# A hybrid attention layer: where the dense values' low halves, a memset, a probability buffer and x's last additions stand

### Which function is being tuned?

```python
h = rms_norm(x, ln_g)                                   # x: (1024, 1024)
qa, ka, va, ga, qb, kb, vb, gb = split(h @ w_in)        # w_in: (1024, 3328)
ya = mixture_of_dilations(norm(qa), norm(ka), va, bias) # 8 dilated heads with a relative bias
yb = gqa_dense(rope(norm(qb)), rope(norm(kb)), vb)      # 8 dense query heads, 2 key/value heads
y = concat([ya * silu(ga), yb * silu(gb)])
x = x + y @ w_out
x = x + (p @ w_ple) * sigmoid(x @ w_pgate)
```

### Which lines change?

- The low halves of the dense values (`vb_low`) leave VectorE's projection steps and are computed in two halves during the last values' projection, before the second and third `largest`.
- The zeroing of the values' last tile moves from VectorE to GpSimd. GpSimd then begins its splits when all keys and queries have their low halves (`item_lo`), and no longer when the dense values have theirs (`vb_lo`).
- The first of the three buffers for dilated probabilities is `x_n2`, no longer a part of `probs`; so the first dilated `largest` waits for no transposes, and the second waits for those of unit 6 where it waited for those of unit 7.
- `PAIRS` is 21, so `LATE` goes from 30 to 28. `add_x(0)` stands ahead of slice 27 (before: 28), `add_x(1)` and the low half of the transposed new x ahead of slice 28 (before: 29 and 30); ScalarE's copy of the transposed new x also ahead of slice 28 (before: 30). TensorE does both groups of `transpose_xnew` before the second embedding product.

```diff
--- before.py
+++ after.py
@@ -131,7 +131,7 @@
 
 
 
-LATE = 30
+LATE = PAIRS + 7
 
 
 def in_pair(n):
@@ -271,11 +271,11 @@
             sq = alloc(st, "sq", [P, 2, 512])
             rope_tmp = alloc(st, "rope_tmp", [P, 2, 512])
         with ExitStack() as st:
-            probs = alloc(st, "probs", [P, max(2 * SEQ, 3 * PAD_A)])
+            probs = alloc(st, "probs", [P, 2 * SEQ])
         with ExitStack() as st:
             alloc(st, "probs_0", [P, SEQ])
             va_end = alloc(st, "VA_last", [HD, 512])
-        alloc(ctx, "place5", [P, max(2 * SEQ, 3 * PAD_A)])
+        alloc(ctx, "place5", [P, 2 * SEQ])
 
         with ExitStack() as st:
             tab_k = alloc(st, "tab_k", [P, 4, MT, HD // 2])
@@ -514,19 +514,22 @@
         def tiles_of(u):
             return TILES_A if u >= NB else MT
 
+        def dilated_probs(j):
+
+            return (x_n2, probs[:, 0:SEQ], probs[:, SEQ:2 * SEQ])[j][:, 0:PAD_A]
+
         def padded_of(u):
 
             if u < NB:
                 return probs[:, u % 2 * SEQ:u % 2 * SEQ + SEQ]
-            at = (u - NB) % 3 * PAD_A
-            return probs[:, at:at + PAD_A]
+            return dilated_probs((u - NB) % 3)
 
         def probs_of(u):
             return padded_of(u)[:, 0:keys_of(u)]
 
         def probs_before(u):
 
-            return u - 2 if u < NB + 2 else u - 3
+            return u - 2 if u < NB else u - 3
 
         def s_banks(u):
             b = 6 if u % 2 == 0 else 0
@@ -656,9 +659,11 @@
 
             def zero_pad(j):
 
-                if j < 2:
-                    gp.wait_ge(t_ready, 2 * (NB - 2 + j) + 2)
-                gp.memset(probs[:, j * PAD_A + KEYS_A:(j + 1) * PAD_A], 0.0).then_inc(pad_zero, 1)
+                if j:
+                    gp.wait_ge(t_ready, 2 * (NB - 3 + j) + 2)
+                else:
+                    gp.wait_ge(vb_lo, MT)
+                gp.memset(dilated_probs(j)[:, KEYS_A:PAD_A], 0.0).then_inc(pad_zero, 1)
 
             def split_slice(s):
                 slice_in(gp, s)
@@ -702,22 +707,25 @@
                 if by_pool(s):
                     split_slice(s)
 
-            gp.wait_ge(vb_lo, MT)
+            gp.wait_ge(item_t, N_ITEMS)
+            gp.memset(VAT[HD:, LAST_M].bitcast(F32), 0.0).then_inc(va_zero, 1)
+            gp.wait_ge(va_zero, 1)
+            gp.wait_ge(item_lo, N_ITEMS)
             for s in range(S_OUT, S_OUT + EARLY):
                 split_slice(s)
             for u in range(UNITS):
                 if u == NB - 1:
-                    zero_pad(0)
+                    zero_pad(1)
                 if u >= 2:
                     ot_add(u - 2)
                 if u % 4 == 3 and u >= 7:
                     gate_heads(u // 4 - 1)
                 if u == NB - 1:
-                    zero_pad(1)
+                    zero_pad(2)
                 if u % 4 == 3 and u < UNITS - 1:
                     divide_gate(u // 4)
                 if u == 0:
-                    zero_pad(2)
+                    zero_pad(0)
                 if u == 8:
                     split_p()
                 if u in SPLIT_AT:
@@ -1091,8 +1099,8 @@
                     kv = ps[:, b, :].rearrange("p (t c) -> p t c", t=2)
                     dv.tensor_copy(rawV[:, 2 * b:2 * b + 2, :], kv[:, :, NKV * HD:]).then_inc(v_raw, 1)
 
-            def vb_low():
-                for m in range(MT):
+            def vb_low(tiles):
+                for m in tiles:
                     dv.wait_ge(vb_hi, m + 1)
                     src = rawV[:, m, :].rearrange("p (h d) -> p h d", d=HD)
                     dv.scalar_tensor_tensor(out=VB[:, m, :, HD:], in0=src, scalar=rstd[:, m:m + 1],
@@ -1141,18 +1149,12 @@
                     strip_sum(STRIP_STEPS[step])
                 if step == KT - 1:
                     item_sums(7)
-                if step == KT + 3:
-                    vb_low()
                 if step == 0:
                     row_stats(*STATS[step])
                     bias_table()
                     tables()
                 if item_at(step) is not None and step != KT - 1:
                     item_low(item_at(step))
-                if step == KT + 5:
-
-                    dv.wait_ge(item_t, N_ITEMS)
-                    dv.memset(VAT[HD:, LAST_M].bitcast(F32), 0.0).then_inc(va_zero, 1)
                 if step in STATS and step:
                     row_stats(*STATS[step])
                 if step == KT:
@@ -1180,7 +1182,8 @@
                     dv.tensor_reduce(negmax[:, u:u + 1], s_banks(u), AX.X, ALU.min).then_inc(max_done, 1)
                     return
                 dv.wait_ge(u_in[h % BIASES], 16 * len(STRIP_RUNS) * (h // BIASES + 1))
-                dv.wait_ge(t_ready, 2 * probs_before(u) + 2)
+                if u > NB:
+                    dv.wait_ge(t_ready, 2 * probs_before(u) + 2)
                 row = U[:, h % BIASES, :]
                 bias = bass.AP(row.tensor, row.offset + KEYS_A - 1, [row.ap[0], [-1, KEYS_A]])
                 dv.tensor_tensor_reduce(out=probs_of(u), in0=s_banks(u)[:, 0:KEYS_A], in1=bias,
@@ -1214,8 +1217,10 @@
                 if m == 1:
                     largest(0)
                 if m == 3:
+                    vb_low(range(MT // 2))
                     largest(1)
                 if m == TILES_A - 1:
+                    vb_low(range(MT // 2, MT))
                     largest(2)
                     pt_low(0, 0)
                     pt_low(0, 1)
@@ -1252,11 +1257,10 @@
             for q in range(PAIRS, NS - S_OUT):
                 if q == PAIRS + 3:
                     yt_low(2)
-                if q == LATE - 2:
+                if q == LATE - 1:
                     add_x(0)
-                if q == LATE - 1:
+                if q == LATE:
                     add_x(1)
-                if q == LATE:
                     xn_low()
                 lo_slice(S_OUT + q)
             for i, (c, c0, c1, _) in enumerate(PARTS):
@@ -1420,7 +1424,7 @@
             def transpose_probs(u):
                 pe.wait_ge(exp_done, u + 1)
                 if u >= NB:
-                    pe.wait_ge(pad_zero, min(u - NB + 2, 3))
+                    pe.wait_ge(pad_zero, min(u - NB + 1, 3))
                 for b in range(2):
                     if u >= 1:
                         pe.wait_ge(pt_lo, 2 * (u - 1) + b + 1)
@@ -1548,9 +1552,10 @@
             pe.wait_ge(p_split, 1)
             pe.wait_ge(ot_out, UNITS)
             pe.wait_ge(y_read, UNITS // 4)
+            embed(0)
             for c in range(2):
-                embed(c)
                 transpose_xnew(c)
+            embed(1)
             for n, (c, c0, c1, _) in enumerate(PARTS):
                 for k in range(KT):
                     s = S_GATE + KT * c + k
```

### Where does the old version spend its time?

The page is one execution under the profiler, slowest core; times in us unless marked ns, Lnnn a source line. Parts: engine busy times, 40 slices in busy tenths (PEclk is TensorE's granted clock), DMA queues, the critical chain, the costliest instruction groups (busy, mean ns, idle before and its releaser), DMA issues.

```text
span 197.4 us, 3132 instructions; the slowest of 8 cores (196.1 to 197.4 us)
## 1 busy us (share of the span) xinstructions
PE 191.4 (97%) x1067; PEld 160.1 (81%) x1067; DVE 152.4 (77%) x272; ACT 133.0 (67%) x251; POOL 67.6 (34%) x94
## 2 busy tenths in 40 slices
PE   7999999999999999999999999999999999998992
PEld 3588888888998889987788877899988989876892
DVE  5468878811999899899899977898878974587841
ACT  4467656602978897896799525698978985555810
POOL 0000000042525520000000199999997996410000
PEclk9999999999999999999999999999999999999999
DMA  6999999999999999937211710279888814689011
GB/s 154 245 297 345 321 315 332 246 225 225 296 301 312 284 323 259 203 86 124 90 53 53 175 42 2 76 184 142 181 155 262 157 34 114 169 177 305 36 53 53
DMA packets 22527, 36.54 MB, mean 185 GB/s; under 512 B 2208, under 2 KB 9120, under 8 KB 22512
## 3 DMA queue, kind: packets, MB, share of 16 engines
q1 hardware_dynamic: 21360, 32.16, 61.5%
q10 hardware_dynamic: 1152, 4.19, 7.3%
HBM read 35.78 MB, written 0.57 MB: 184 GB/s over the span
## 4 chain that ended last, share of the span: by engine, by line
PE 59%; DVE 23%; POOL 6%; ACT 4%; DMA 4%; issue 3%; ACTq 0%; POOLq 0%; DVEq 0%
PE ps L1271 12%; PE ps L1273 12%; PE ps L1272 12%; PE ps L1430 4%; PE ps L1446 4%; DVE KTA L1069 4%; DVE w_low L962 4%; PE ps L1318 4%; DMA w_loaded<-w_pgate_d 4%; PE ps L1333 4%; PE ps L1398 2%; PE ps L1399 2%; ACT w_high L735 2%; DVE KTB L1069 1%; ACT KTA L804 1%
## 5 line engine op out<-in xcount | busy, mean ns | idle before, releaser
L1271 PE MATMUL ps<-w_high,hT 128*128 128x512 f32 (+1 forms) x166 | 59.5, 359 | 0.0
L1273 PE MATMUL ps<-w_low,hT 128*128 128x512 f32 (+1 forms) x166 | 58.3, 351 | 0.0
L1272 PE MATMUL ps<-w_high,hT 128*128 128x512 f32 (+1 forms) x166 | 58.3, 351 | 0.0
L962 DVE TENSOR_TENSOR w_low<-w_loaded,w_high 128x512 fp32r<-128x512 f32 x57 | 37.5, 698 | 10.6 <-ACT w_high L735 10.4
L735 ACT ACTIVATE w_high<-w_loaded 128x512 fp32r<-128x512 f32 x57 | 33.9, 624 | 14.8 <-PE ps L1273 5.8
L1271 PEld LDWEIGHTS ps<-w_high,hT 128*128 128x128 f32 x166 | 31.2, 188 | 5.0 <-issue 0.5
L1273 PEld LDWEIGHTS ps<-w_low,hT 128*128 128x128 f32 x166 | 31.2, 188 | 4.6
L1272 PEld LDWEIGHTS ps<-w_high,hT 128*128 128x128 f32 x166 | 31.3, 188 | 4.2
L666 POOL CAST w_high<-w_loaded 128x512 fp32r<-128x512 f32 (+1 forms) x17 | 9.0, 527 | 56.5 <-PE ps L1273 48.7
L667 POOL TENSOR_TENSOR w_low<-w_loaded,w_high 128x512 fp32r<-128x512 f32 (+1 forms) x17 | 21.3, 1251 | 1.4
L1193 DVE TENSOR_TENSOR PT<-ps,PT 128x512 fp32r<-128x512 f32 (+1 forms) x32 | 18.4, 617 | 3.7 <-ACT PT L902 3.7
(11 more groups left out here) (202 smaller groups left out, 374.4 us busy)
## 6 DMA issues: line engine op xcount, KB each, us to landing
w_loaded<-stream_d SPq DMA_DIRECT2D x48, 256.0 KB, 10.9
x_rows<-x_rows_d ACTq DMA_DIRECT2D x8, 512.0 KB, 8.6
hT_loaded<-stream_d SPq DMA_DIRECT2D x7, 512.0 KB, 11.9
w_loaded<-w_out_d SPq DMA_DIRECT2D x13, 256.0 KB, 3.9
w_loaded<-w_pgate_d SPq DMA_DIRECT2D x13, 256.0 KB, 5.4
U<-strip_scratch SPq DMA_DIRECT2D x8, 216.0 KB, 7.1
w_loaded<-stream_d SPq DMA_DIRECT2D x8, 128.0 KB, 11.6
U<-strip_scratch SPq DMA_DIRECT2D x8, 128.0 KB, 7.5
```

The costliest lines, as they stand in the source:

```text
L962: dv.tensor_tensor(low(s), loaded(s), high(s).bitcast(F32), ALU.subtract).then_inc(w_lo_dve, 1)
L1271: pe.matmul(dst, lhs[0], rhs[0], start=first, stop=False, skip_group_check=skip)
L1272: pe.matmul(dst, lhs[1], rhs[0], start=False, stop=False, skip_group_check=skip)
L1273: return pe.matmul(dst, lhs[0], rhs[1], start=False, stop=last, skip_group_check=skip)
```

### How fast was the old version?

| | |
|---|---|
| time, median of 3 runs | 198.52 us (198.44 to 198.82) |
| span of the profiled execution, slowest core | 197.4 us (cores 196.1 to 197.4) |
| median span of the dies | 196.9 and 196.3 us |
| granted TensorE clock | 1.00 (core 0: 0.996) |
| TensorE busy | 191.4 us, 97% |
| VectorE busy | 152.4 us, 77% |
| ScalarE busy | 133.0 us, 67% |
| GpSimd busy | 67.6 us, 34% |

### What did the forecast say?

TensorE was taken to bound the kernel, with short waits for other engines costing time. 198.52 us + 0.75 (GpSimd's later start) - 0.93 (tail) = 198.3 us, range 197.4 to 199.1; earlier gains were swallowed.

### What happened to the run time?

Run time went up by 1.6%.

| | before | changed |
|---|---|---|
| time, median | 198.52 us | 202.1 us |
| ratio to before | | 1.0161 (95% interval 1.0138 to 1.0185) |
| span of the profiled execution, slowest core | 197.4 us | 199.6 us |
| spans of the eight cores | 196.1 to 197.4 us | 198.3 to 199.6 us |
| granted TensorE clock by core | 1.00 (core 0: 0.996) | 1.000 on cores 1, 2 and 7; 0.991 on the other five |

A forecast was written before the change was run, and what follows sets the result against it.

The forecast's parts named there:

- the forecast +0.75 us: GpSimd's splits start 1.9 us later; 0.8 us is left at 149, so TensorE's start at its OT addition, 161.9, moves 0.75 later.
- its other side: GpSimd's delay also stalls the first OT transposes near 136 us; a second stall or late slice gives 199.2 us; slower: 0.19.
- the forecast -0.93 us: First embedding product to first gate product: 4.5 us holding 3.6 us of work; xnT copies hide behind the second embedding, saving 0.9.
- The gap before the first scores: At about 115 us the dense keys' last subtractions end at about 114.4, not 115.31, removing a TensorE gap of about 0.3 us.
- the free buffer: Near 145 to 148 us the free first buffer of dilated probabilities gains TensorE 0.2 to 0.5 us, swallowed by the later wait.

### Why was the prediction wrong?

**The main cause.** The change moves eight small subtractions of VectorE, both of whose tensor operands lie in SBUF, from a moment when GpSimd stands idle to one when GpSimd is splitting weight slices. There they go from 0.35 us each to 0.69 to 1.45 us, 7.42 us in all for 2.19 us before. They stand in VectorE's order ahead of the row extremes and ahead of the low halves of the probabilities, so TensorE waits 0.48 us before the transposes of attention unit 0 and 2.48 us before those of unit 1. With the low halves and GpSimd's start put back in the changed kernel, and all else left changed, the time is 0.9982 of before, where the changed kernel on the same chip is at 1.0200. With GpSimd paused around the subtractions, in the same place, they take 0.34 us each, and both waits are gone.

**The step that failed: moving the subtractions was taken as free.** The prediction counted what their absence gives at the old place, and what waits for them there, but had no term for what they cost at the new place. A sum by old durations (2.19 us) would have shown little: the place has room for 1.13 us twice, as the run with the paused GpSimd shows. The duration itself changed, and the trace of before held two hints. The eight instructions ran only while GpSimd was waiting for them. And where another VectorE instruction with two tensor operands in SBUF did meet GpSimd's splits, GpSimd's cast took 1.07 us, where most take 0.61:

```profile
118.00 0.92 DVE L1171 SCALAR_TENSOR_TENSOR VA<-VA_last,small,VA 64x512 fp32r<-64x512 f32 x1 [0.79 <-ACT VA L883]
118.33 1.07 POOL L666 CAST w_low<-w_loaded 128x512 fp32r<-128x512 f32 x1
```

The page "SBUF — State Buffer" of the Trainium skill (section "🔬 SBUF: two separate sides") describes a port pair that a VectorE operation with two SBUF inputs and a GpSimd operation that reads SBUF share as an exclusive lock for the whole of an instruction. The trace of the changed kernel agrees: one subtraction gets through for each GpSimd instruction (3.91 us for four, against 3.91 us from the first's start at 119.61 to the fourth's end at 123.52 on GpSimd), while VectorE's subtraction with one operand in PSUM keeps its 0.73 to 0.75 us beside the same GpSimd work.

**How it adds up.** On core 2, which keeps its clock, TensorE loses 0.64 us before unit 0 (start to start 126.26 - 125.39, less 0.23) and 2.65 us before unit 1 (131.43 - 128.55, less 0.23): 3.3 us. Short waits of the kernel before that are gone in the changed one give back 1.3 us: 0.28 before the first scores, 0.72 around the transposes of units 7 and 8, 0.29 at the OT transpose at 161.94. That leaves 2.0 us, and the first embedding matmul of core 2 moves from 177.82 to 179.82. On the three cores that keep their clock that matmul moves by 2.0 to 2.4 us, on the five that are granted a lower clock behind the hole by 2.9 to 3.4 us. From the transposes of unit 1 to that matmul the five take 49.9 to 50.2 us and the three 48.4 us, so the lower clock goes with 1.5 to 1.8 us; part of that is offset, since the first scores of the five come 0.4 to 0.9 us earlier than before and those of the three within 0.3 us of it. The slowest core's span in the two profiled executions grows by 2.2 us only (197.4 to 199.6), since the slowest core of before, core 2, had a slow tail that the change removes, while the time of those executions grows by some 3 us. What makes up the rest is not shown.

**GpSimd's later start, the forecast +0.75 us: it came, but its cost did not.** The prediction had GpSimd begin its splits at about 114.4 and still be late for an addition of OT near 162 us. GpSimd does start them at 114.59 on core 2, for 112.53 before. But the bigger wait for VectorE puts TensorE so far back that GpSimd in turn waits for others: it idles 0.75 us before 140.13 on core 2 and 1.93 us before 141.27 on core 0, and TensorE waits for no addition of OT. Where the move of the low halves was made alone, and VectorE was held up little, TensorE did wait for GpSimd: 1.51 us at 144.09, at the first OT transpose, which the prediction named as its other side. The later start is only part of that wait: GpSimd also took 1.5 us more than before from its first split to that addition, which the prediction did not foresee. The whole was then 1.0129 of the time before.

**The tail, the forecast -0.93 us: right on the core that was read, absent on the others and not seen in the time.** The prediction took the whole stretch beyond its work as saved. Core 2, the slowest of the profiled execution, took 4.51 us from the first embedding matmul to the first gate matmul, since a late slice held up x's second addition (ScalarE waited 1.77 us for its transfer). Six other cores took 3.57 to 3.72 us and one 4.09; the new order takes 3.65 us on every core. So the change saves 0.86 us on one core, 0.43 on another and 0.07 on a third, and costs 0.1 us or less on five. Even with core 2's tail mended, core 0's span of 196.7 us would have been the longest, so an estimate from these spans gives at most 0.7 us (197.4 - 196.7). On another chip, with a lower clock, the tail's change alone measured 1.0004 of the time before (0.9977 to 1.0030), where the forecast gain would be 0.9953.

**What was right.** The gap before the first scores is gone (on core 0 they start at 114.71, 0.24 us behind the start of the matmul before them), and VectorE's wait of 1.20 us before its first dilated pass falls to 0.18 us with the free buffer. Once the low halves are back, the free buffer, the memset on GpSimd and the new tail together leave 0.9982 (0.9958 to 1.0005): at most a small gain.

### What carries over to other kernels?

Before moving a VectorE instruction with two SBUF operands, look at what GpSimd does at the new time, not only at whether VectorE has room: a long GpSimd instruction can add most of its length to each short VectorE one (here 0.35 us became 1.45 beside subtractions of 1.29 us). Several tiny instructions look like the worst shape for this, as each may wait anew, though no run here tried one larger instruction in their place. The hold-up goes both ways, so GpSimd's own later work can be what comes late. A gain at the end of a kernel that is read from the slowest core should be read on all cores first, because the slowest core may be slow for a reason that the others don't share.

### What was not expected of the hardware?

- The same eight subtractions beside the same kind of GpSimd work took 7.42 us in the changed kernel and 2.16 + 1.12 us in the kernel with the move alone, where it was GpSimd's instruction that grew (1.29 to 2.15 us). The start of one engine's work against the other's seems to decide who waits; what exactly hands over the turn was not settled.
- After the same hole in TensorE's work (2.5 us of wait) five cores went to the lower clock level for some microseconds and three did not (0.991 against 1.000 as the mean over the span), within one execution. In this execution the five had started their first scores at 114.4 to 114.7 us and the three at 115.1 to 115.2. In other executions other cores went down. What tells them apart is open.
- The same kernel before took 198.5 us on one chip and 205.7 and 206.2 us on two others. The kernels profiled on those two were granted 0.92 to 0.95 of the clock over the span.
